# Two pieces of the modulation product moved from TensorE to VectorE, and the order of the weight slots changed

## The edit

Pieces 10 and 11 of `w_ada` are multiplied by VectorE: piece 10 before its first update of the residual `x2`, piece 11 between the second and the third of four. TensorE no longer multiplies them after the logits; it sums the two products after the ranks. The order of the slots is changed so that the slots of pieces 10 and 11 (2 and 3) are reloaded ahead of slot 1, which holds the second half of `w_out`, and slot 8 comes last. With that, the working space of the second block moves from slots 3 to 6 to slots 4 to 7, and the loads of its first weights wait for other pieces of the last experts.

```diff
--- before.py
+++ after.py
@@ -39,8 +39,8 @@
 CAP = 64
 RING = 9
 PRO_RING = 4
-FILL = [4, 5, 6, 7, 0, 1, 8, 2, 3]
-POST_SLOTS = [7, 0, 1, 8]
+FILL = [4, 5, 6, 7, 0, 2, 3, 1, 8]
+POST_SLOTS = [0, 2, 3, 1]
 SLOT = 4096
 UNROLL = 3
 CHUNKS_E = 6
@@ -252,9 +252,8 @@
         silc = silc_t[:, :, :]
         ada_sb = [view(ws, 8192 + 512 * i, [512]) for i in range(2)]
         ada_late = view(tok_f, 0, [512])
-        ada_last = [view(work_f, o, [512]) for o in (3072, 4736)]
         mod_acc = ([ring[:, 8, KT * T + 512 * i:KT * T + 512 * (i + 1)] for i in range(4)]
-                   + [sb("mod_acc4", [P, 512])[:, :]])
+                   + [sb("mod_acc4", [P, 512])[:, :], None] + [view(work_f, o, [512]) for o in (3072, 4736)])
         x2sq = view(work_f, 1024, [KT, T])
         shift_d = view(work_f, 5384, [KT, P])
 
@@ -279,7 +278,7 @@
         memT = view(tok_f, 0, [KT, T])
 
 
-        ws2 = ring[:, 3:7, :].rearrange("p a b -> p (a b)")
+        ws2 = ring[:, 4:8, :].rearrange("p a b -> p (a b)")
         sbq = view(ws2, 0, [6, T])
         sbk = view(ws2, 1536, [6, T])
         sbv = view(ws2, 3072, [TT, SB_W])
@@ -313,8 +312,10 @@
         def pos(kind, i):
             return PRO.index((kind, i))
 
+        DVE_ADA = [4, 5, 6, 7, 8, 10, 11]
+
         def on_dve(n):
-            return PRO[n][0] == "ada" and 4 <= PRO[n][1] < 9
+            return PRO[n][0] == "ada" and PRO[n][1] in DVE_ADA
 
         def halves_before(n):
             return 2 * sum(not on_dve(x) for x in range(n))
@@ -355,7 +356,7 @@
             def pro_freed(n):
 
                 if on_dve(n):
-                    sp_.wait_ge(S("mod_acc"), PRO[n][1] - 3)
+                    sp_.wait_ge(S("mod_acc"), DVE_ADA.index(PRO[n][1]) + 1)
                 else:
                     sp_.wait_ge(S("halves_used"), halves_before(n + 1))
 
@@ -397,11 +398,11 @@
             for m in range(RING):
                 if m < 4:
                     sp_.wait_ge(*at("y_ready"))
-                elif m == 6:
+                elif m == 8:
                     sp_.wait_ge(*at("logits"))
                     sp_.wait_ge(S("mod_sum"), 5)
                 else:
-                    pro_freed(N_PRO - PRO_RING + [4, 5, 7, 8].index(m))
+                    pro_freed(pos(*[("out", 0), ("ada", 10), ("ada", 11), ("out", 1)][m - 4]))
                 load(moe_dst(m), moe_src(m // CHUNKS_E, m % CHUNKS_E), S(f"moe_in{moe_slot(m)}"))
             sp_.wait_ge(*at("npass_ready"))
 
@@ -437,10 +438,10 @@
 
             for n in range(N_POST):
                 s = post_slot(n)
-                if n < 3:
-                    freed(3 + n, g_early)
+                if n < 2:
+                    freed(4 + n, g_early)
                 elif n < 4:
-                    freed(0, g)
+                    freed(n - 2, g)
                 elif n < 9:
                     sp_.wait_ge(S("lin_done"), [2, 5, 6, 8, 10][n - 4])
                 elif n < 11:
@@ -618,7 +619,7 @@
 
             def mod_sum(x, bank, c0):
 
-                pe.wait_ge(S("mod_acc"), x - 3)
+                pe.wait_ge(S("mod_acc"), DVE_ADA.index(x) + 1)
                 for j in range(4):
                     last = mm(B(bank)[:, c0 + j:c0 + j + 1], mod_acc[x - 4][:, j * P:(j + 1) * P], ones[:, 0:1],
                               start=True, stop=True)
@@ -777,7 +778,7 @@
             def ada_turn(x, bank):
                 pe.wait_ge(S("ada_copied"), pe_ada(x) + 1)
                 for j in range(4):
-                    last = tr(B(bank)[:, j * P:(j + 1) * P], (ada_last[x % 2] if x >= 10 else ada_late)[:, j * P:(j + 1) * P])
+                    last = tr(B(bank)[:, j * P:(j + 1) * P], ada_late[:, j * P:(j + 1) * P])
                 last.then_inc(S("ada_turned"), 1)
 
             for i in range(RT):
@@ -1027,8 +1028,6 @@
             w_out_part(19, 1, range(4)).then_inc(S("halves_used"), 1)
             second_norm(2)
             second_norm(3).then_inc(*mark("logits"))
-            ada_product(10, 6)
-            ada_product(11, 7)
             pe.wait_ge(*at("sel_mask"))
             mm(B(4)[:, 0:E_N], pos_tri[:, :], selm[:, 0, :], start=True, stop=True)
             mm(B(4)[:, E_N:2 * E_N], ones[:, :], selm[:, 0, :], start=True, stop=False)
@@ -1036,8 +1035,8 @@
             for i in range(TT):
                 last = mm(B(5)[0:1, 0:E_N], ones[:, 0:1], selm[:, i, :], start=i == 0, stop=i == TT - 1)
             last.then_inc(*mark("ranks"))
-            ada_turn(10, 6)
-            ada_turn(11, 7)
+            mod_sum(10, 7, 0)
+            mod_sum(11, 7, 4)
 
             def gather(g):
 
@@ -1078,7 +1077,6 @@
             last.then_inc(*mark("wt_turned"))
             turn_x(1)
             pe.wait_ge(*at("npass_ready"))
-            pe.wait_ge(S("ada_summed"), 7)
             pe.wait_ge(*at("wtT_ready"))
             pe.wait_ge(S("b_down_in"), 16)
             down_bias(range(KT))
@@ -1547,7 +1545,7 @@
 
             def ada_copy(x, bank):
                 ac.wait_ge(S("halves_used"), halves_before(pos("ada", x)) + 2)
-                A(ada_last[x % 2] if x >= 10 else ada_late, B(bank), ACT.Copy).then_inc(S("ada_copied"), 1)
+                A(ada_late, B(bank), ACT.Copy).then_inc(S("ada_copied"), 1)
 
             for i in range(RT):
                 ac.wait_ge(S("moba_m"), i + 1)
@@ -1634,8 +1632,6 @@
             for i in range(TT):
                 last = A(prob[:, i, :], logit[:, i, :], ACT.Exp, bias=small[:, 40 + i:41 + i])
             last.then_inc(*mark("prob_e"))
-            ada_copy(10, 6)
-            ada_copy(11, 7)
 
 
             def x_out(g):
@@ -2030,10 +2026,12 @@
             ch.link(V.memset(selT, 0.0))
             ve.sem_inc(*mark("zeroed"))
 
+            mod_piece(10)
             for b in range(4):
                 if b == 2:
                     ve.wait_ge(*at("wsh_spread"))
                     V.tensor_copy(lbias[:, :], B(7)[:, 0:E_N]).then_inc(*mark("lbias_out"))
+                    mod_piece(11)
                 ve.wait_ge(S("halves_used"), halves_before(pos("out", 0)) + b + 1)
                 for jj in range(2):
                     k = 2 * b + jj
@@ -2118,10 +2116,8 @@
             ch.link(V.tensor_scalar(last_pass[:, :], cnt[:, 1, :], -1.0, None, ALU.add))
             ve.sem_inc(*mark("npass_ready"))
 
-            ada_sum(10, 6)
-            ada_sum(11, 7)
-            ve.wait_ge(S("ada_summed"), 7)
-            ch.link(V.tensor_tensor(mods[:, 40:48], mods[:, 40:48], par[:, 40:48], ALU.add))
+            ve.wait_ge(S("mod_sum"), 7)
+            ch.link(V.tensor_tensor(mods[:, 40:48], B(7)[:, 0:8], par[:, 40:48], ALU.add))
             expert_row(0)
             select_weighted(0, 0)
             ve.wait_ge(*at("wt_turned"))
```

## What the kernel has to compute

```python
mods = jax.nn.silu(c) @ w_ada + b_ada                 # 1024 -> 6 * 1024
shift1, scale1, gate1, shift2, scale2, gate2 = jnp.split(mods[:, None, :], 6, axis=-1)
...
logits = (h @ w_router + b_router).astype(jnp.float32)
top_val, top_idx = lax.top_k(logits, TOP_K)           # 4 of 32 experts
weights = jax.nn.softmax(top_val, axis=-1)
...
def expert_block(args):
    tok, e = args
    xb = h[tok]
    gu = xb @ w_gate_up[e] + b_gate_up[e]
    gate = jnp.minimum(gu[:, :D_FF], SWIGLU_LIMIT)
    up = jnp.clip(gu[:, D_FF:], -SWIGLU_LIMIT, SWIGLU_LIMIT)
    act = (up + 1.0) * gate * jax.nn.sigmoid(SWIGLU_ALPHA * gate)
    return act @ w_down[e] + b_down[e]
```

## Baseline

| | |
|---|---|
| median of 3 runs | 1597.52 us (1594.67 to 1599.12) |
| the profiled execution | 1595.94 us, span in the profile 1594.2 us |
| TensorE busy | 1512.1 us (95%) |
| VectorE busy | 369.2 us (23%) |
| ScalarE busy | 285.0 us (18%) |
| moved from HBM | 501.49 MB, 315 GB/s over the span |
| expert gate/up products (L1110) | 456.5 us busy, 40.3 us of idle time before them ended by transfers of `w_gate_up` |

### One profiled run, no edit

The page is one execution under the profiler, slowest core; times in us unless marked ns, Lnnn a source line. Parts: engine busy times, 40 slices in busy tenths (PEclk is TensorE's granted clock), DMA queues, the critical chain, the costliest instruction groups (busy, mean ns, idle before and its releaser), DMA issues.

```text
span 1594.2 us, 20391 instructions
## 1 busy us (share of the span) xinstructions
PE 1512.1 (95%) x8382; PEld 780.1 (49%) x8383; DVE 369.2 (23%) x712; ACT 285.0 (18%) x451; POOL 34.6 (2%) x86
## 2 busy tenths in 40 slices
PE   5999899999999999999999989989999999999998
PEld 3876686733333333333333333333333875888443
DVE  2476442322111111111112112112111233301003
ACT  2123411311111111111111111111111231100000
POOL 5000120000000000000000000000000000000000
PEclk9999998999999999999999999999999999999999
DMA  9856203889999999999999999999999641444420
GB/s 347 293 208 224 94 4 116 372 339 429 428 428 429 428 428 428 430 428 429 428 428 428 429 430 428 429 428 428 428 430 411 244 153 59 160 157 159 158 105 27
DMA packets 75038, 503.24 MB, mean 316 GB/s; under 512 B 5278, under 2 KB 8496, under 8 KB 50416
## 3 DMA queue, kind: packets, MB, share of 16 engines
q1 hardware_dynamic: 72240, 498.22, 76.1%
q10 hardware_dynamic: 2752, 4.34, 0.8%
HBM read 501.49 MB, written 1.05 MB: 315 GB/s over the span
## 4 chain that ended last, share of the span: by engine, by line
PE 70%; DMA 25%; DVE 2%; ACT 1%; ACTq 1%; issue 0%; SPq 0%; DVEq 0%
DMA ring<-in_w_gate_up 24%; PE psum L1110 15%; PE psum L1146 10%; PE psum L1375 6%; PE psum L1390 5%; PE psum L643 5%; PE psum L1197 3%; PE psum L1063 3%; PE psum L568 2%; PE psum L1047 2%; PE psum L981 2%; PE psum L1332 2%; PE psum L1400 2%; PE psum L1103 1%; PE psum L690 1%; PE psum L1347 1%
## 5 line engine op out<-in xcount | busy, mean ns | idle before, releaser
L1110 PE MATMUL psum<-ring,work 128*64 128x512 f32 x2048 | 456.5, 597 | 40.3 <-DMA ring<-in_w_gate_up 40.3
L1110 PEld LDWEIGHTS psum<-ring,work 128*64 128x64 f32 x2048 | 140.8, 137 | 354.7 <-issue 272.7
L1146 PE MATMUL psum<-ring,work 128*64 128x512 f32 x1024 | 226.8, 595 | 1.0
L2145 DVE TENSOR_SCALAR work<-psum 128x512 f32<-128x512 f32 x32 | 22.1, 692 | 623.7 <-PE psum L1110 623.7
L1146 PEld LDWEIGHTS psum<-ring,work 128*64 128x64 f32 x1024 | 70.8, 137 | 136.4 <-issue 127.8
L1657 ACT ACTIVATE work<-work 128x512 f32<-128x512 f32 x32 | 20.1, 629 | 440.7 <-DVE work L2145 440.7
L1375 PE MATMUL psum<-xT,ring 128*128 128x256 f32 x448 | 96.9, 379 | 0.0
L1375 PEld LDWEIGHTS psum<-xT,ring 128*128 128x128 f32 x448 | 85.0, 190 | 11.5
L1390 PE MATMUL psum<-ring 128*128 128x512 f32 x192 | 82.6, 592 | 0.0
L643 PE MATMUL psum<-ring 128*128 128x256 f32 (+1 forms) x368 | 81.0, 382 | 1.1 <-DMA ring<-in_w_in 1.1
L643 PEld LDWEIGHTS psum<-ring 128*128 128x128 f32 (+1 forms) x368 | 68.9, 188 | 14.0 <-issue 2.1
(11 more groups left out here) (434 smaller groups left out, 1265.1 us busy)
## 6 DMA issues: line engine op xcount, KB each, us to landing
ring<-in_w_gate_up SPq DMA_DIRECT2D x128, 2048.0 KB, 36.5
ring<-in_w_down SPq DMA_DIRECT2D x72, 2048.0 KB, 39.7
ring<-in_w_ada SPq DMA_DIRECT2D x12, 2048.0 KB, 12.6
ring<-in_w_up SPq DMA_DIRECT2D x8, 2048.0 KB, 7.5
ring<-in_w_in SPq DMA_DIRECT2D x6, 2048.0 KB, 8.3
ring<-in_w_out SPq DMA_DIRECT2D x4, 2048.0 KB, 8.4
ring<-in_w_in_sb SPq DMA_DIRECT2D x4, 2048.0 KB, 22.8
ring<-in_w_mem_kv SPq DMA_DIRECT2D x1, 2048.0 KB, 9.2
```

Source lines behind the costliest of these rows:

```text
L1110: ins = mm(B(1 + u)[CAP * h:CAP * (h + 1), :], xe[:, k % 4, k // 4, :], w[:, k % 2, c0:c0 + 512], start=False, stop=k == KT - 1)
L1146: last = mm(B(3)[CAP * h:CAP * (h + 1), :], act[:, k % 4, k // 4, :], w[:, k % 4, 512 * h:512 * (h + 1)], start=k == 0, stop=k == KT - 1)
```

## Forecast, written ahead of the run

The expert-weight stream, starting with expert 0's first released slot, was taken to bound the kernel. Only the merged reductions counted, -0.3 us, with zero for the clock: from a three-run median of 1597.52 us to 1597.2 us, range 1594.0 to 1600.8.

## Measured

The edit hardly moved the run time (+0.25%).

| | before | after |
|---|---|---|
| median | 1595.97 us (1593.01 to 1599.23, 20 runs) | 1600.28 us (1593.54 to 1602.26, 20 runs) |
| ratio | | 1.0025, 95% interval 1.0016 to 1.0034 |
| profiled execution, span | 1595.94, 1594.2 us | 1601.14, 1599.3 us |
| TensorE busy | 1512.1 us | 1513.0 us |
| VectorE busy | 369.2 us | 381.4 us |

The change costs 0.25%, 4.3 us between the medians, clear of the noise but within 0.3%. The forecast was 1597.2 us in a range of 1594.0 to 1600.8 us, a gain of 0.3 us. The measured time lies in that range, with the wrong sign. That it lies there is in part luck: the forecast started from a median of three runs, 1597.52 us, 1.55 us above that of 20 runs, and 4.3 us on top of it would have been 1601.8 us.

A forecast was written before the change was run, and what follows sets the result against it.

The forecast's parts named there:

- I take no shift for it: TensorE's clock after 4 us more idle: full instead of half gives back 1 to 3 us, longer half costs as much; zero taken.
- the strongest way to the other side: Half clock from the bias products up to the first released slot: some 5 us more, 1602.5 us.
- The two reductions become one wait: about 0.3 us earlier: On VectorE before the weight turn, two reductions of 0.25 us become one wait: about 0.3 us earlier.
- the time goes with the first slot that expert 0 gives back: The expert-weight stream runs without a gap from expert 0's first released slot, for which SyncE waited until 330.05 us.
- reloading two slots earlier is worth nothing by itself: Reloads come up to 20 us earlier, but nine slots stay nine: the ring fills sooner and the pause before 330.05 grows.
- the two pieces fit into VectorE's idle time: Second piece fits the 6.91 us idle before the third x2 update; the first ends before ScalarE can use the first update.
- 7 x 0.75 + 0.5: Work added on VectorE: the prediction's sum for each of two pieces, given as about 6.0 us.
- The later loads of the second block: Post-MoE loads are issued a piece later, still behind a queue of several transfers; no time in the sum.
- the two products had not held back the selection of rows: Products of 5.34 us delayed ranks about 1.4 us, but VectorE reads ranks only after h2 updates end at 312.62; none arrives.

## Review

### Why the prediction was wrong by the clock, and where it held

**Main cause.** The change takes from TensorE the work that brought its clock back ahead of the first expert: two products of 5.34 us together after the router's logits, and eight transposes between the ranks and the gather (the matmuls that pick the first expert's rows). The clock falls to half at the logits in both kernels, at 306.6 us before, inside the first product, and at 305.3 us after, 0.35 us behind TensorE's last work for the logits. Before, it is full again from 310 to 320 us. After, TensorE stands idle for 3.89 us and the clock stays at half until 332 us. The gather takes 3.68 us in place of 1.94, the bias products behind it (sixteen matmuls of `down_bias`) 7.19 in place of 4.91, and expert 0 gives its first slot of the weight ring back 29.98 us after the logits in place of 23.86.

Either piece of work, put back on the changed kernel without the other and with nobody reading what it writes, takes the loss away. With 32 matmuls of the shape of the products after the logits the ratio to the kernel before is 1.0001 (0.9992 to 1.0009) in place of 1.0025. With the two sums over partitions (of the products that VectorE now makes) moved right behind the logits it is 1.0017, and with eight transposes put behind the ranks besides it is 0.9987 (0.9978 to 0.9997).

**The Trainium skill**, in "TensorE: Matmul & The Clock Gate", Part 1, says that TensorE's clock is cut to 1.2 GHz by default and that activity releases it to 2.4 GHz. The rows agree on the two levels: windows that lie between two changes read 0.50 or 1.00. It says too that the number of matmuls that run at the slow clock varies from run to run of one kernel. The granted clocks agree, and the times go with them: the kernel before, with its two products made over only 32 of their 512 columns, has five runs from 1590.06 to 1592.95 us at a granted clock of 0.988 to 0.990, and seven from 1595.65 to 1599.08 us at 0.984 to 0.987.

**The step that failed** is "I take no shift for it", said of the clock. The prediction had seen that an idle TensorE could hold its clock at half for longer, had priced half clock from the bias products to the first released slot at some 5 us and 1602.5 us, and named that as the strongest way to the other side. It then weighed the two directions alike and put zero into the sum. That way is what came: 6.1 us more between the logits and the first slot in the trace, 4.3 us between the medians. The size was near, but its place was not: from the bias products on the trace lost 2.9 us, and the other 3.2 us came ahead of them, in the sums over partitions and the gather. The zero had no row behind it. With the products alone cut to 32 columns, and the transposes kept, the clock could go either way (0.9995, in the two groups above); the change takes both away, and the three kernels without either (the sums moved, as changed, the old order of slots) measured 1.0017, 1.0025 and 1.0032.

**"The two reductions become one wait: about 0.3 us earlier"** was right for VectorE and wrong in its balance. VectorE was past the reductions 10.09 us after the logits in place of 10.38. But the prediction had the path on VectorE, which was so before, and left out the two sums that replace the transposes on TensorE. After, the path runs through TensorE: the sums stand ahead of the gather and took 3.57 us at half clock; the selection was ready at 311.93 + 0.42 = 312.35 us and the gather began at 314.05 us, 1.7 us later. At full clock, in the run with the unread matmuls, the sums took 1.95 us: the gather began 0.52 us later after the logits than in the kernel before, the bias products came 0.54 us sooner behind it, and nothing was lost. The place of the sums alone is not the cause: moved out of the way they left 1.0017 (1.0006 to 1.0028), an interval that overlaps that of the changed kernel, so their share is not separated.

**What held.** The prediction said that the time goes with the first slot that expert 0 gives back: the rest of the span after it is 1264.1 to 1264.3 us in eight kernels. It said that reloading two slots earlier is worth nothing by itself: the DMA engines moved 0 GB/s from 320 us until the first slot came back, and with the old order of slots and only the pieces on VectorE the ratio was 1.0032 (1.0020 to 1.0045). It said that the two pieces fit into VectorE's idle time: from the load of piece 11 to the logits it is 40.30 us in both kernels. A piece took 6.00 us, as stated, though 7 x 0.75 + 0.5 makes 5.75. The later loads of the second block cost nothing. And the two products had not held back the selection of rows, which was ready 7.36 us after the logits before and 7.37 us after.

**Open**: why the clock comes back in one execution ahead of the bias products and in another only in expert 0. The granted clock on record for every run shows that it differs also within one kernel: of the 20 runs of the changed kernel the nine at 0.982 or 0.983 took 1600.25 to 1602.26 us, and the four at 0.986 or 0.987 took 1593.54 to 1598.23 us. It is a mean over the span, and only one execution of each kernel was traced, so where the clock differed in the others is not shown.

### What to carry to other kernels

Work that is off the critical path on TensorE may still pay, as here, by bringing the clock back for the short chain behind it: before it is moved, read the granted clock over the steps that follow, and price these steps at either level. If it has to go, unread matmuls or transposes in its place are a cheap test of whether the loss is the clock (1.0025 to 1.0001, 1.0017 to 0.9987 here). Reloading the ring earlier was worth nothing here, since the same slot still ended the wait.

### What the runs showed of the hardware

- The same bias products (32 rows, 256 columns) took 7.19 us at half clock and 3.71 us at full, and the gather 3.68 and 1.94 us. TensorE was busy through the 7.19 us of the bias products of the changed kernel, and the clock was at 0.50 to their end.
- More work was faster: eight transposes of 1.97 us in all lowered the ratio to the kernel before from 1.0017 to 0.9987.
- A quarter of the matmuls took the same time: 32 matmuls in four groups of 32 columns of the array 5.34 us, 8 in one group 5.32 us.
- The clock fell near the logits in all eight traces, from 1.9 us ahead of them to 0.4 us behind them, with TensorE busy or idle after it; the kernels differ in when it came back.
